# A decoder layer on one core: the samples' columns made ahead of the token tiles, four low parts ahead of evacuations, weight units later in the queue of transfers

### What is the reference?

```
xn = rmsnorm(x, ln1_w);  z = xn @ w_in          # 1024 -> 3592 columns
attn = moba_attention(qa, k_all, v_all)          # 8 heads x 64; samples read 8 pages of 128 cached tokens
h, C, n, m = mlstm_chunkwise(qm, km, vm, i, f)   # 4 heads x 128, decayed by the gates i and f
x = x + concat(attn, norm(h) * sigmoid(om)) @ w_out
x = x + square(relu(rmsnorm(x, ln2_w) @ w_up)) @ w_down
y = rmsnorm(x, lnf_w)                            # with k, v, C, n, m also returned
```

### What does the change do?

Three edits, with no instruction added or taken away.

1. The samples' transposes stand ahead of those of the token tiles (and their job in `JOBS`), ScalarE copies them out ahead of the first `x_hi`, VectorE makes their columns ahead of the first `x_lo`.
2. On VectorE the low parts of groups 4 to 7 stand at the head of slots 5 to 8, ahead of the evacuation and the tasks. Those from group 8 on stay behind the tasks.
3. A unit's number is larger by one slot.

```diff
@@ plan()
     job("param", 0)
+    job("xs", 0)
     for n in range(4):
         job("x1", n)
-    job("xs", 0)
@@ loads()
-    units = [(4 * r - 11.5, ("unit", r)) for r in range(4, G_MLP // 2)]
+    units = [(4 * r - 10.5, ("unit", r)) for r in range(4, G_MLP // 2)]
@@ TensorE
-            for n in range(4):
-                x_to_cols(("x1", n), n, (2, 3))
             out = open_job(pe, "xs", 0)
             pe.wait_ge(x_in[NT], 16)
             for j in range(KT):
                 mm = pe.transpose(out[:, j * NS:(j + 1) * NS], x_s[:, j * P:(j + 1) * P], ident[0:NS, 0:NS])
             done(mm)
+            for n in range(4):
+                x_to_cols(("x1", n), n, (2, 3))
@@ ScalarE
             square_sum(2)
+            out = full(act, "xs", 0)
+            free(act.activation(xn_s[:, :, :].rearrange("p j b -> p (j b)"), out[:, 0:KT * NS], ACT.Copy), "xs", 0)
             evacuated(act, "param", 0)
             for n in range(4):
                 x_hi(("x1", n), n, 1)
                 if n == 1:
                     split(0)
-                    out = full(act, "xs", 0)
-                    free(act.activation(xn_s[:, :, :].rearrange("p j b -> p (j b)"), out[:, 0:KT * NS], ACT.Copy),
-                         "xs", 0)
@@ VectorE, the start
-            x_lo(("x1", 0), 0, 1)
-            x_lo(("x1", 1), 1, 1)
             evacuated(dve, "xs", 0)
...
-            x_lo(("x1", 2), 2, 1)
-            x_lo(("x1", 3), 3, 1)
+            for n in range(4):
+                x_lo(("x1", n), n, 1)
@@ VectorE, the slots
             for s in range(N_HALVES):
+                n = split_at(s)
+                if n is not None and n < 2 * WSLOTS:
+                    if n == WSLOTS:
+                        dve.wait_ge(s_w_lo_ok, WSLOTS)
+                    weight_lo(dve, n, n % WSLOTS, n // 2 % 2)
...
                 for name in TASKS[s] if s else ():
                     task(*name)
-                n = split_at(s)
-                if n is not None and n < POOL_LO:
-                    if n == WSLOTS:
-                        dve.wait_ge(s_w_lo_ok, WSLOTS)
+                if n is not None and 2 * WSLOTS <= n < POOL_LO:
                     weight_lo(dve, n, n % WSLOTS, n // 2 % 2)
```

### Where does the old version spend its time?

How to read it: one execution, slowest core, us unless ns; L and a number is a source line. 1 busy time by engine, 2 the same in 40 slices (tenths; PEclk the granted TensorE clock), 3 DMA queues, 4 the chain that set the end, 5 groups by cost and what they waited for, 6 DMA issues and landing times.

```text
span 726.7 us, 15198 instructions
## 1 busy us (share of the span) xinstructions
PE 697.6 (96%) x5563; PEld 649.3 (89%) x5563; DVE 452.4 (62%) x894; ACT 296.6 (41%) x568; POOL 312.0 (43%) x229
## 2 busy tenths in 40 slices
PE   5989899998999999899999999999999999999996
PEld 5979698886868687699999999999999999999996
DVE  4377988887352438435688686675758567485133
ACT  5342363635344222125555533443352443434222
POOL 5323989932142235133535814417061440705531
PEclk9999899999999999999999999999999999999999
DMA  8708898854456969923401331314233131333103
GB/s 245 223 1 221 262 286 257 257 157 116 146 154 193 286 196 184 267 89 95 138 1 59 116 117 64 112 59 151 82 115 115 58 115 59 123 111 116 59 1 119
DMA packets 88633, 100.41 MB, mean 138 GB/s; under 512 B 5374, under 2 KB 64338, under 8 KB 88570
## 3 DMA queue, kind: packets, MB, share of 16 engines
q1 hardware_dynamic: 74566, 92.91, 41.4%
q10 hardware_dynamic: 14004, 6.67, 3.9%
HBM read 92.92 MB, written 6.64 MB: 137 GB/s over the span
## 4 chain that ended last, share of the span: by engine, by line
PE 82%; DVE 8%; DMA 3%; ACT 3%; issue 2%; SPq 1%; POOL 1%; ACTq 0%; DVEq 0%; POOLq 0%
PE acc L895 7%; PE acc L896 7%; PE acc L897 7%; PE acc L1399 5%; PE acc L1398 5%; PE acc L1400 5%; PE acc L1364 4%; PE acc L1365 4%; PE acc L1366 4%; PE scr L1399 3%; PE scr L1400 3%; PE scr L1398 3%; PE scr L1364 3%; PE scr L1365 3%; PE scr L1366 3%
## 5 line engine op out<-in xcount | busy, mean ns | idle before, releaser
L895 PE MATMUL acc<-act_hi,w_hi 128*128 128x256 f32 (+1 forms) x416 | 124.1, 298 | 3.0 <-DVE w_lo L1484 3.0
L896 PE MATMUL acc<-act_lo,w_hi 128*128 128x256 f32 (+1 forms) x416 | 119.4, 287 | 0.0
L897 PE MATMUL acc<-act_hi,w_lo 128*128 128x256 f32 (+1 forms) x416 | 119.2, 287 | 0.0
L1995 POOL TENSOR_TENSOR h_lo<-relu,h_hi 128x520 fp32r<-128x520 f32 x32 | 44.3, 1388 | 167.2 <-ACT h_hi L1786 166.9
L1950 POOL TENSOR_TENSOR prod<-kv,Qb 128x1024 f32<-128x1024 f32 x32 | 83.5, 2640 | 39.8 <-DVE S L2181 16.6
L895 PEld LDWEIGHTS acc<-act_hi,w_hi 128*128 128x128 f32 x416 | 80.6, 194 | 10.0 <-issue 8.7
L1484 POOL TENSOR_TENSOR w_lo<-raw,w_hi 128x1024 fp32r<-128x1024 f32 x20 | 47.5, 2378 | 93.5 <-ACT w_hi L1477 93.5
L896 PEld LDWEIGHTS acc<-act_lo,w_hi 128*128 128x128 f32 x416 | 80.8, 194 | 0.0
L897 PEld LDWEIGHTS acc<-act_hi,w_lo 128*128 128x128 f32 x416 | 80.4, 193 | 0.0
L2498 DVE TENSOR_TENSOR xT<-acc,xT 128x260 f32<-128x260 f32 x64 | 26.4, 426 | 55.1 <-PE acc L1400 55.1
L2479 DVE TENSOR_TENSOR zT<-acc,rstd 128x264 f32<-128x264 f32 (+1 forms) x56 | 23.6, 423 | 52.3 <-PE acc L897 49.2
(11 more groups left out here) (422 smaller groups left out, 2323.0 us busy)
## 6 DMA issues: line engine op xcount, KB each, us to landing
kv<-in_cache_k_dram SPq DMA_DIRECT2D x64, 256.0 KB, 3.5
kv<-in_cache_v_dram SPq DMA_DIRECT2D x64, 256.0 KB, 3.2
raw<-in_w_up_dram SPq DMA_DIRECT2D x16, 1024.0 KB, 5.4
raw_d<-in_w_down_dram SPq DMA_DIRECT2D x12, 1024.0 KB, 5.0
raw<-in_w_in_dram SPq DMA_DIRECT2D x14, 512.0 KB, 5.4
raw<-in_w_in_dram SPq DMA_DIRECT2D x7, 1024.0 KB, 8.0
x_tok<-in_x_prompt_dram SPq DMA_DIRECT2D x8, 512.0 KB, 8.6
raw<-in_w_out_dram SPq DMA_DIRECT2D x4, 1024.0 KB, 6.7
```

What stands on the lines that cost most here:

```text
L895: pe.matmul(out, w_hi[:, slot, k, :], hi[k][:, cols], start=(n == 0), stop=False)
L896: pe.matmul(out, w_hi[:, slot, k, :], lo[k][:, cols], start=False, stop=False)
L897: mm = pe.matmul(out, w_lo[:, slot, k, :], hi[k][:, cols], start=False, stop=(n == KT - 1))
L1995: pool.tensor_tensor(h_lo[:, t, :], relu2[:, t % 2, :], h_hi[:, t, :].bitcast(F32), ALU.subtract).then_inc(s_hs_lo, 1)
```

### How fast was the old version?

| | us |
|---|---|
| median of 3 runs (lowest to highest) | 728.91 (727.82 to 729.06) |
| the profiled execution | 728.38 |
| its span in the profile | 726.7 |
| TensorE busy | 697.6 (96%) |
| VectorE busy | 452.4 (62%) |
| GpSimd busy | 312.0 (43%) |
| ScalarE busy | 296.6 (41%) |

### What did the forecast say?

TensorE, busy 96%, bounds the kernel through its work, holes and half clock; VectorE's chain feeds its third wait. 728.38 minus 2.2, 3.3 and 1.5 is 721.4; forecast 721.6 us with the median 0.5 higher, range 718.0 to 725.8 (8 in 10).

### Did it help?

The edit saved 1.0% of the run time.

| | before | changed | ratio, 95% interval |
|---|---|---|---|
| median of 4 runs each | 728.98 us | 721.95 us | 0.9899 [0.9883, 0.9916] |
| profiled execution | 728.38 us, span 726.7 | 722.32 us, span 720.6 | |
| mean granted clock | 0.986 | 0.989 | |

The kernel is 7.0 us faster by the medians, 6.1 us by the spans of the two profiles. The forecast was 721.6 us. The page's first part answers to the earlier trace rows: TensorE's share rose by one point, its work is the same.

What follows compares the result with a forecast made beforehand.

Steps and rivals of the forecast that it cites:

- The start (edit 1): TensorE's first half starts at 10.35 instead of 12.54 us: 2.2 us, bounds 0 and 4.3.
- no clock gain at the start: First half of matmuls: stays at half clock, since transposes do not count as activity for the clock; no gain added.
- just hold: Start: low parts of the third and fourth bank come at 11.9 and 12.8, TensorE needs them at 12.3 and 13.1.
- upper bound of 4.3 us: Start: the most edit 1 gives, if TensorE is at full clock from 10.3 on, 2.1 us more.
- Edit 2 by itself: Groups 4 to 7: the 3.0 us wait goes, a lead of about 2 us, worth nothing if the score evacuation stays.
- the step for both edits: Edits 2 and 3: unit 4 waits until 51.05, not 56.2; four pages follow until 57, are there by 61.
- The transfers with the low parts: Edits 3 and 2: earlier pages bring the first score evacuation from 79.10 to 75.8; 3.3 us, bounds -0.5 and 5.0.
- the start at 58.6: Slot 8: group 7's low part cannot start earlier, since ScalarE makes its high part at 57.52 behind the gates' last rows.
- The clock behind the scores: Behind the first score evacuation, half clock for 5.6 us before: the shorter wait gains 1.5 us, bounds 0 and 2.3.
- PEclk near 1: Sign expected in the window behind the first score evacuation, where the kernel before read 0.51.
- The later units: Units after unit 5: issued later but hidden, cost 0; tightest is unit 6, 12.4 us from issue to use.
- more than forecast: Rival: unit 16 no longer shares queues with the last value pages, 1.9 us, plus all the clock: 718.9 us; chance 0.12.

Runs made afterwards that it cites:

- edit 1 alone: The kernel before with only the samples' transposes, copies and columns moved ahead at the start; 726.02 us, ratio 0.9956 to before.
- edit 3 alone: The kernel before with only the units' numbers larger by one slot; 725.21 us, ratio 0.9951 to before.
- the hole filled with transposes: The kernel before with nine more 128x128 identity transposes in TensorE's idle time ahead of the first half; 728.60 us, ratio 0.9997 to before.
- only unit 5 later: The change, but of all units only unit 5 stands one slot later, the others where they were before; 721.94 us, ratio 0.992 to before.
- filled: The change with 16 unread matmuls in slot 14, where TensorE waits ahead of the second scores; 722.33 us, ratio 0.9918 to before.
- second profile of the change: The changed kernel run once more with nothing altered; 722.04 us, ratio 0.9908 to before.
- the fillings: 16 unread matmuls in slot 14, added to the change (722.33 us) and to the change with group 7's high part made earlier (721.95 us).

### Why was the prediction right, and where not?

- **Total.** 721.6 forecast, 721.95 measured. The start gave 1.2 us more than its term and the clock 1.5 us less than its own; that they cancel to within 0.4 us is luck. The last line of the sum is off as well: 721.4 and the 0.5 us of the median are 721.9, not 721.6.
- **The start (edit 1): mechanism right, undersized.** Forecast 2.2, measured 3.4 in the profile, of which 2.3 are the hole, and 3.2 by edit 1 alone. The term that failed is "no clock gain at the start": I read one pair of rows, transposes slow ahead of the half and fast behind it, as transposes not raising the clock. In the profile of edit 1 alone transposes were all that TensorE had done, and the half ran at 2.4 GHz from its second matmul on. With edit 3 alone the half began at that pace too, behind transposes and a hole of 2.44 us, and fell to half at 13.59. But with the hole filled with transposes TensorE had run transposes alone until 12.7, and the half was slow until 15.4. The Trainium skill, "TensorE: Matmul & The Clock Gate", Part 4 (PE-mode transpose), says that transposes do not count as activity for the clock the way matmuls do. The profiles of edit 1 and of edit 3 alone do not agree, that of the filled hole does, so these runs leave the rule open. What they do show is the pace of the half: it takes 4.0 us in all eight profiles with edit 1 and 4.2 to 5.5 in the six without. From TensorE's first wait to slot 5's evacuation it is 32.9 to 33.0 us with edit 1 and 35.7 to 37.1 without: the gain is 2.7 to 4.1 us depending on which profile of the old order is taken.
- **The low parts of the columns.** They were to "just hold". They did in the change, whose half began at half clock: no wait for one is in its list (the thirteenth start, at 12.66, comes 0.31 us behind the twelfth). In six of the other seven profiles with edit 1 the clock was up earlier, and TensorE waited 0.31 to 0.46 us for one. So the term's upper bound of 4.3 us, the whole half at full clock, left VectorE out; in none of these profiles is the half shorter than 4.0 us. VectorE's step of 1.38 us takes 0.23 at its new place.
- **Edit 2 by itself: wrong.** "Worth nothing" overlooked that the low part also frees the unit's buffer. I had that in the step for both edits (unit 4 at 51 and not 56) and left it out of the one for edit 2. Unit 5 and the pages are issued no earlier for it, but the pages no longer have two megabytes ahead of them, and land 5.2 us after their issue, not 7.7. It gives 2.4 us alone. In the change the same hole is closed only once.
- **The transfers with the low parts: right.** 3.3 forecast, 3.1 measured. Of the path: VectorE's wait for group 7's high part (1.52 us, in the forecast as the start at 58.6) and the two waits of 0.8 us for products are what is left in it. The first was then worth 1.6 us between the marks when taken away.
- **The clock behind the scores: wrong size.** 1.5 forecast, 0 measured in this profile; TensorE waited 2.30 us, where I had "up to 2.4", and the clock fell: the sign "PEclk near 1" did not come. Where it did not fall (only unit 5 later, or filled) the profiles are 0.5 to 0.9 us ahead of this one and level with the second profile of the change, and the medians show nothing. That VectorE's low parts and sums set the pace there is the likely reason; it was not tried.
- **The later units: right.** ScalarE never waits for `raw` between 62 and 160 us.
- **The rival "more than forecast"** rested on the value pages' wait. Its longest is 1.7 us in the change and 2.2 in its second profile, 1.9 before.
- **The sum**: 2.3 + 1.1 + 3.1 + 0 is 6.5 us; the spans say 6.1, and the 0.4 are lost behind the first score evacuation (647.6 and 648.0), which is within what this stretch differs by anyway. The medians say 7.0.

### What carries over to other kernels?

When a step is made earlier, follow what it frees as well as who waits for its result: here a weight's low part was worth 2.4 us because the buffer's next megabyte went out 5 us sooner and had landed before the pages came; the pages themselves were issued no earlier. Edits that pay through the same late resource do not add; find the shared wait first and count it once. Count a gain between two fixed marks on the engine that sets the pace, and take more than one profile of each order: in the changed order this repeated within 0.04 us, in the old one only within 0.5, and once it was off by 1.6. The rest of the span moved by up to 3.3 us from profile to profile; how much of that is the granted clock was not worked out.

### What did the hardware show that was not expected?

- The same wait at the same place lowers the clock in one execution and not in another: 2.3 us ahead of the first score evacuation, PEclk 0.50 behind it in the change, 1.00 with only unit 5 later. A value page's wait of 1.9 us in the profile of before had no half clock behind it, one of 1.7 us in the change had (0.72 in 290 to 296). A clock gain from a wait that only gets shorter should be given a chance, not a full price.
- Half clock kept away at one place (the fillings) brought no time.
- VectorE's product of 128x64 values took 1.38 us at 10.62, while GpSimd was busy, and 0.23 us at 7.55, while it was idle; a low part takes 1.23 us alone and 2.26 beside a product of GpSimd. In all six profiles of the old start the small product ended 0.08 or 0.09 us behind GpSimd's own low part (12.00 and 11.91 before), whether it took 1.38, 1.60 or 1.67 us. So VectorE seems to stand until GpSimd's instruction is done rather than to run slower, and 1.15 us of the hole at the start were this. It was not tried by itself.
